# Another order of scans, products, exponentials and sums of squares in the attention half of an HGRN2 layer

**Profile.** One profiled execution on the slowest core, in us unless ns is written; L12 is line 12 of the kernel. 1 busy time (PEld: TensorE's weight loads), 2 busy tenths in 40 slices (PEclk: granted clock), 3 DMA queues, 4 the chain that ended last, 5 costly groups with the idle time before them and its releaser, 6 DMA issues.

```text
span 2232.4 us, 34526 instructions; the slowest of 8 cores (2220.8 to 2232.4 us)
## 1 busy us (share of the span) xinstructions
PE 1708.8 (77%) x10496; PEld 900.4 (40%) x10496; DVE 1506.4 (67%) x1812; ACT 1335.6 (60%) x1686; POOL 471.7 (21%) x850
## 2 busy tenths in 40 slices
PE   3768877888779887798876679967778787865777
PEld 1345445544555455554554334423323232321233
DVE  2735667657666676666766436637899999997744
ACT  2735565565565665656556223338999999997311
POOL 1012212332122211323112300001222323132300
PEclk9789989999899998999988579978888898987889
DMA  9212131221312112111112246520313132213255
GB/s 196 80 29 39 31 59 30 41 54 36 59 26 44 21 30 40 27 24 23 29 31 39 40 107 204 177 30 10 47 29 48 20 47 39 38 29 76 76 168 180
DMA packets 119394, 131.20 MB, mean 59 GB/s; under 512 B 97808, under 2 KB 97936, under 8 KB 115114
## 3 DMA queue, kind: packets, MB, share of 16 engines
q0 software_dynamic: 40192, 54.53, 15.5%
q1 hardware_dynamic: 75952, 66.08, 10.7%
q10 hardware_dynamic: 3072, 8.39, 1.2%
HBM read 151.63 MB, written 31.88 MB: 82 GB/s over the span
## 4 chain that ended last, share of the span: by engine, by line
PE 49%; issue 17%; DVE 15%; ACT 12%; DMA 3%; POOLq 2%; POOL 2%; DVEq 1%; ACTq 0%; SPq 0%
PE ps L670 22%; PE ps L579 5%; PE ps L685 3%; PE ps L847 2%; DVE arena L1499 2%; DMA arena<-o 2%; PE ps L871 2%; ACT arena L1147 2%; PE ps L596 2%; DVE arena L1400 2%; DVE arena L1404 2%; PE ps L857 2%; POOLq L382 1%; ACT arena L1183 1%; ACT arena L1180 1%
## 5 line engine op out<-in xcount | busy, mean ns | idle before, releaser
L670 PE MATMUL ps<-arena 128*128 128x512 bf16 (+1 forms) x2560 | 549.1, 370 | 0.2
L670 PEld LDWEIGHTS ps<-arena 128*128 128x128 bf16 x2560 | 250.3, 100 | 247.3 <-issue 43.5
L446 POOL TENSOR_SCALAR arena<-arena,small 128x128 bf16<-128x128 f32 x544 | 233.2, 449 | 381.8 <-DVE arena L1349 223.2
L1353 DVE SCALAR_TENSOR_TENSOR arena<-arena,small,ps 128x128 f32<-128x128 f32 x512 | 145.2, 342 | 138.8 <-PE ps L718 117.8
L871 PE MATMUL ps<-arena 128*128 128x512 bf16 (+1 forms) x640 | 176.7, 397 | 73.1 <-ACT arena L1147 59.9
L847 PE MATMUL ps<-arena 128*128 128x512 bf16 (+1 forms) x640 | 154.6, 409 | 65.3 <-DVE arena L1466 63.9
L1147 ACT ACTIVATE arena<-ps,rgvh 128x512 f32<-128x512 f32 (+1 forms) x320 | 180.4, 654 | 12.8 <-PE ps L871 9.2
L685 PE MATMUL ps<-arena 128*128 128x256 bf16 x1152 | 154.4, 293 | 20.0 <-DVE arena L1363 20.0
L479 POOL TENSOR_TENSOR arena<-arena 128x2048 f32<-128x2048 f32 x16 | 74.6, 4663 | 420.4 <-DVE arena L1484 420.4
L1020 ACT ACTIVATE arena<-ps 128x512 f32<-128x512 f32 (+1 forms) x160 | 87.0, 555 | 126.9 <-PE ps L670 126.3
L1461 DVE SCALAR_TENSOR_TENSOR arena<-ps,rgv,arena 128x2047 f32<-128x2047 f32 (+1 forms) x48 | 112.2, 2337 | 46.8 <-ACT arena L1123 46.8
(11 more groups left out here) (166 smaller groups left out, 3286.8 us busy)
## 6 DMA issues: line engine op xcount, KB each, us to landing
arena<-hgw POOLq DMA_DIRECT2D x16, 1024.0 KB, 8.9
arena<-adaw POOLq DMA_DIRECT2D x12, 1024.0 KB, 9.2
arena<-x SPq DMA_DIRECT2D x4, 2048.0 KB, 36.7
arena<-rgw POOLq DMA_DIRECT2D x32, 256.0 KB, 6.7
arena<-x SPq DMA_DIRECT2D x16, 512.0 KB, 6.1
x<-arena SPq DMA_DIRECT2D x16, 512.0 KB, 3.3
arena<-x SPq DMA_DIRECT2D x64, 128.0 KB, 2.9
out<-arena ACTq DMA_DIRECT2D x64, 128.0 KB, 3.0
```

Of the source, the lines that this page charges most:

```text
L446: e.tensor_scalar(out=Sbf[di][:, n, :], in0=Tst[di][(j - 1) % 4], scalar1=RV[d][:, n:n + 1], scalar2=1.0, op0=ALU.mult, op1=ALU.mult).then ...
L670: mm = e.matmul(proj_bank(h, k)[:, 0:sz], lhsT=wq[:, kc, i * 128:(i + 1) * 128], rhs=hT0[:, kc, s0:s0 + sz], start=(kc == 0), stop=(kc == 7))
L1353: e.scalar_tensor_tensor(out=t, in0=Tst[di][(j - 1) % 4], scalar=RV[d][:, n:n + 1], in1=src, op0=ALU.mult, op1=ALU.add).then_inc(v_T, 1)
```

**Old kernel.**

| | before |
|---|---|
| time, median of 3 runs (lowest to highest) | 2230.46 us (2230.22 to 2232.59) |
| profiled execution: its own time, its span | 2234.09 us, 2232.4 us |
| TensorE busy | 1708.8 us (77%) |
| VectorE busy | 1506.4 us (67%) |
| ScalarE busy | 1335.6 us (60%) |
| GpSimd busy | 471.7 us (21%) |
| TensorE busy in 709.8 to 741.1 us, an attention half | 18.72 of 31.30 us |
| TensorE busy in 741.1 to 776.9 us, the projections after it | 35.80 of 35.80 us |

**Task.**

```python
q = silu(h @ w_q); v = h @ w_v; g = h @ w_g
f = lb + (1 - lb) * sigmoid(h @ w_z)            # for z forward and z backward
logf, k = log(f), 1 - f
# chunks of 64 positions, state S (128 x 128)
b = cumsum(logf)                                # within the chunk
scores = einsum('tk,sk,tsk->ts', q, k, exp(b_t - b_s)) masked to s <= t
o = scores @ v + (q * exp(b)) @ S
S = exp(b_last) * S + (k * exp(b_last - b)).T @ v
y = (rms(o_forward + o_backward) * silu(g)) @ w_out
```

**Patch.** The scans of unit B come ahead of unit A's Q and K products on VectorE, and these products are split into Q and K and set between the readouts. ScalarE runs unit B's exponentials ahead of the third square. TensorE runs the first two sums of squares ahead of the next output block, and the last one after the first projection of the next step.

```diff
 def pe_heads(e):
                         if hp < NH and (hp > 0 or 4 * bi + i >= 12):
                             pe_proj(e, hp, bi, i)
+                        if bi == 0 and i == 0 and ha > 0:
+                            pe_ss(e, ha - 1, 4)
...
                     pe_attn_block(e, ha, b, vu)
...
-                pe_ss(e, ha, 4)
+            pe_ss(e, NH - 1, 4)

 def pe_attn_block(e, h, b, vu):
...
+            if 0 < b < 3 and h < NH - 1:
+                pe_ss(e, h, b - 1)
             pe_out_block(e, h, b)
-            if b > 0:
+            if b >= 3 or b > 0 and h == NH - 1:
                 pe_ss(e, h, b - 1)

 def act_heads(e):
                     act_rstd(e, ha, b)
-                    if b < 4:
-                        act_sq(e, ha, b + 1)
                     if b == 1 and hp < NH:
                         act_exp(e, hp, 1)
                         act_rates(e, hp)
+                    if b < 4:
+                        act_sq(e, ha, b + 1)

-        def dve_QK(e, h, u):
+        def dve_Q(e, h, u):
...
+        def dve_K(e, h, u):
...
 def dve_heads(e):
                     elif b == 1:
-                        dve_QK(e, hp, 0)
-                    elif b == 2:
                         dve_scan(e, hp, 1)
                     elif b >= 3:
                         dve_readout(e, ha, b - 3)
                 if hp < NH:
+                    dve_Q(e, hp, 0)
                     dve_readout(e, ha, 2)
+                    dve_K(e, hp, 0)
                 dve_readout(e, ha, 3)
                 if hp < NH:
-                    dve_QK(e, hp, 1)
+                    dve_Q(e, hp, 1)
+                    dve_K(e, hp, 1)
                 dve_readout(e, ha, 4)
```

More of the change, by code:

```diff
@@ L1388, in dve_scan @@
                                  op0=ALU.add, op1=ALU.mult).then_inc(v_scan, 1)
-        def dve_QK(e, h, u):
+        def dve_Q(e, h, u):
             c0, n = TU[u]
             ts = slice(c0 * 128, (c0 + n) * 128)
-            halves = [qs[:, ts], QQ[h % 2][:, 0, ts], QQ[h % 2][:, 1, ts], KK[h % 2][:, 0, ts], KK[h % 2][:, 1, ts]]
-            q4, Q0, Q1, K0, K1 = [v.rearrange("p (c g j) -> p g c j", g=2, j=64) for v in halves]
-            e1, s4, e2 = [b[u].rearrange("p (g c j) -> p g c j", g=4, j=64) for b in (lu, su, du)]
+            q4, Q0, Q1 = [v.rearrange("p (c g j) -> p g c j", g=2, j=64) for v in (qs[:, ts], QQ[h % 2][:, 0, ts], QQ[h % 2][:, 1, ts])]
+            e1 = lu[u].rearrange("p (g c j) -> p g c j", g=4, j=64)
             e.wait_ge(a_E, 8 * h + 4 * u + 2)
@@ L1401, in dve_QK @@
                                        op0=ALU.mult, op1=ALU.mult).then_inc(v_Q, 1)
+        def dve_K(e, h, u):
+            c0, n = TU[u]
+            ts = slice(c0 * 128, (c0 + n) * 128)
+            K0, K1 = [KK[h % 2][:, d, ts].rearrange("p (c g j) -> p g c j", g=2, j=64) for d in range(2)]
+            s4, e2 = [b[u].rearrange("p (g c j) -> p g c j", g=4, j=64) for b in (su, du)]
             e.wait_ge(a_E, 8 * h + 4 * u + 4)
@@ L1425, in dve_heads @@
                         dve_v(e, g, u)
-                    dve_QK(e, hp, 0)
-                    dve_QK(e, hp, 1)
+                    for u in range(2):
+                        dve_Q(e, hp, u)
+                        dve_K(e, hp, u)
                     continue
```

**Estimate beforehand.** VectorE was taken to become the limit in the attention half. Transposes 3.2 us earlier, less part lost to the clock, gave likely 2.2 us a head: 15 x 2.2 = 33 us, so 2197 us, range 2176 to 2222.

**Outcome.** The edit cost 1.8% of the run time.

| | before | after |
|---|---|---|
| time, median (lowest to highest) | 2231.53 us (4 runs; 2230.22 to 2398.62) | 2269.55 us (4 runs; 2269.0 to 2271.78) |
| ratio, 95% interval | | 1.0177 [1.0159, 1.0195] |
| span of the profiled execution, slowest core | 2232.4 us | 2267.8 us |
| TensorE busy | 1708.8 us | 1735.7 us |
| VectorE busy | 1506.4 us | 1506.9 us |

In some runs the cores of one die show a lower clock and take longer, as in the run before of 2398.62 us; ratios leave such runs out, and steps are compared on a core that shows none of it.

What follows compares the result with a forecast made beforehand.

Steps and rivals of the forecast that it cites:

- what limits: Attention half: VectorE becomes the limit; projections could start some 8 us earlier, but K's first transposes have only 1.94 us slack.
- VectorE's idle time: Late in the attention half: 2.00 and 1.30 us idle go, some 2 us new; K ends about 1.3 us earlier.
- the clock behind the transposes: TensorE stands 4 to 5 us ahead of K's transposes and may again lose the 1.9 us now lost at the projections.
- the slack: Between last K product and first K transposes: 1.94 us, counted as gain beside K's 1.3 us, together 3.2 us.
- The rival that was named: Squares behind exponentials delay readouts and last K over 1.9 us, clock falling: 1 us a head lost, 2245 us; chance 0.12.

**Why the prediction was wrong.**

**The main cause.** The new order on VectorE leaves a hole, a wait for TensorE, in the middle of the attention half and puts 5.2 us of products that were ready, Q and K of unit A (the first 8 chunks of the next head), behind it, ahead of the head's last K, for which TensorE then stands. With these products alone moved back into the hole, and the rest of the change kept, the kernel took 0.9803 of the time before [0.9707, 0.9899] instead of 1.0177: the last K came 35.11 us after the first mask instead of 39.14, and a step took 67.34 us instead of 72.72.

**Right: what limits.** The prediction said that the first transposes of K, with 1.94 us of slack in the row it read, would tie the step to VectorE once the projections start earlier. In the step shown the projections started 24.9 us after the first mask, against 30.2 us before, so 5.3 us earlier rather than 8, and the tie held: the transposes run 0.36 us behind the last K in the changed kernel, 1.59 us in the kernel before. Moving the last sum of squares alone was faster by 0.7%, with 0.37 us of slack left.

**The step that failed: VectorE's idle time.** The prediction took away 3.3 us of late idle time, added some 2 us of new, and so had the last K 1.3 us earlier. It came 1.81 us later, and idle time ahead of it grew from 6.63 to 8.35 us. The late waits for readouts did go, but they were 2.6 us in the mean of 15 steps; the 3.3 us had been read from one step, and about every other step had 1.3 us less. Larger ones came where VectorE had hardly waited before (under 0.1 us): 1.5 us ahead of the fourth block's masks and 2.1 us ahead of its V copy, a step. Over all blocks, on one core of each kernel, between 175 and 1230 us, VectorE's waits for V products grew from 39.7 to 75.4 us, and those of its masks for scores from 14.5 to 33.9 us. In the kernel before, unit A's products stood ahead of the third masks and the scans ahead of the fourth, so each gave TensorE 5 to 6 us to make the next scores and V product. With the scans ahead of the third and nothing ahead of the fourth, VectorE arrives early and stands 1.46 and 2.65 us in the step shown, and work that was ready does not pass: the last exponential that unit A's products read had ended at 731.08, and they ran from 752.32. The Trainium skill says so of the engine (page "TensorE: Matmul & The Clock Gate", section "Architectural detail: the array is 16× 32×32, not 1× 128×128"): ScalarE and VectorE take their instructions strictly in order. This trace agrees, with the 21 us between these two times.

**The same step, its second part.** TensorE stands too, 3.44 us for the masks behind the scans in the step shown, and the fourth V product after it took 3.44 us, in a stretch granted 0.58, where one at a granted clock of 1.00 took 1.92. That made VectorE's wait longer by up to 1.5 us. In the kernel before this stand was 3.11 us and the V product was slow too (2.39 us in the mean of 14 steps, 3.05 after the change), but VectorE did not wait for it. The prediction counted no clock loss within the half.

**Right in kind, and as large as it allowed for: the clock behind the transposes.** The prediction allowed for 1.9 us lost again when TensorE stands 4 to 5 us ahead of the transposes, and took about 1 us of it into its likely sum. TensorE stood 5.24 us in the step shown, and the way from the transposes to the next states grew from 4.46 to 6.36 us. With 20 extra matmuls in that stand it was back at 4.46 us, and the kernel took 1.0027 of the time before instead of 1.0177, though the last K was as late. This is the larger part of the measured loss; the late K, less the slack that it ate, is the other 0.6 us a step. This loss met no gain, where the sum expected 3.2 us against it.

The Trainium skill (page "TensorE: Matmul & The Clock Gate", section "What's actually happening") states that "the default state is throttled, and activity releases the throttle". The trace agrees: 0.63 granted behind the stand, and 16 matmuls in 5.58 us behind it, in 3.62 us where extra matmuls filled it.

**Term by term.** Forecast were 2.2 us gained a step, measured 2.45 us lost. The last K came 3.1 us later than forecast; the slack gave 1.23 us instead of 1.94, since it was 1.59 in the mean and 0.36 of it stayed; the clock took 1.9 us instead of about 1.

**The rival that was named** for slower, the squares behind the exponentials delaying the last K, gave the right sign by a wrong cause. It had 1 us a step and 2245 us; with the third square put first again in the changed kernel a step took 72.68 us against 72.72. In the step shown the square ended at 747.50, and TensorE, held by the slow V product, came to its sum at 748.76.

**What to carry to other kernels.**

On an engine that runs in order, a long piece of work that is off the path is also the time in which another engine makes the next input. Before moving it, go through both engines' programs in turn with lengths from the trace and see where the mover now arrives early, and what the moved work now stands ahead of. When TensorE is let go earlier, look for the next thing that it will wait for: if that has under 2 us of slack, as here, the gain ends there and a stand with a clock loss may begin, while the same early start with the waited-for work also moved forward was worth 2%.

**What was not expected of the hardware.**

The clock was lost after rather short stands, and not in every step. In the changed kernel with unit A's products moved back into the hole, TensorE stood 1.64 to 3.44 us ahead of the transposes in the first 14 steps. The way from there to the next states was 4.5 us in nine of them, at a granted clock of 1.00 behind the transposes, and 6.0 to 6.2 us in five, at 0.61 to 0.64. Stands of 2.22 us and of 3.44 us had either outcome, while in the changed kernel itself all 14 stands, of 3.80 to 5.25 us, lost it (6.2 to 7.1 us). What tells them apart was not tried.
